# Weighted V of an attention layer: one stationary tile of V high and low parts per head instead of three products per pair of heads

**Trace summary.** How to read it: one execution, slowest core, us unless ns; L and a number is a source line. 1 busy time by engine, 2 the same in 40 slices (tenths; PEclk the granted TensorE clock), 3 DMA queues, 4 the chain that set the end, 5 groups by cost and what they waited for, 6 DMA issues and landing times.

```text
span 545.9 us, 8478 instructions; the slowest of 8 cores (541.3 to 545.9 us)
## 1 busy us (share of the span) xinstructions
PE 522.7 (96%) x3416; PEld 478.9 (88%) x3416; DVE 396.6 (73%) x541; ACT 356.2 (65%) x604; POOL 22.3 (4%) x28
## 2 busy tenths in 40 slices
PE   4989989999999999999999999999999999999994
PEld 4987868899888998889999999999999988888883
DVE  2976567873278634778669799995877739698882
ACT  5936785653666436857456879893565449898851
POOL 1000101000000000000000040000000000000000
PEclk9999999999999999999999999999999969999999
DMA  7802312020221102213069998879888379999941
GB/s 186 293 27 94 126 72 78 0 78 1 79 77 40 40 1 77 78 38 117 1 168 336 337 352 271 276 257 288 268 270 266 86 240 288 328 347 333 321 177 38
DMA packets 27430, 92.11 MB, mean 169 GB/s; under 512 B 3584, under 2 KB 5120, under 8 KB 27392
## 3 DMA queue, kind: packets, MB, share of 16 engines
q1 hardware_dynamic: 27392, 91.57, 51.9%
HBM read 91.04 MB, written 0.52 MB: 168 GB/s over the span
## 4 chain that ended last, share of the span: by engine, by line
PE 57%; DVE 22%; ACT 14%; issue 3%; DMA 2%; SPq 0%; ACTq 0%; DVEq 0%
PE acc L1230 11%; ACT logit L585 7%; DVE w_lob L768 7%; PE acc L1233 4%; PE acc L1143 4%; PE acc L1145 4%; PE acc L1144 4%; DVE w_loa L768 3%; PE acc L1424 3%; PE acc L1425 3%; PE acc L1426 3%; DVE max_tmp L902 3%; PE acc L1459 3%; PE acc L1457 3%; PE acc L1458 3%
## 5 line engine op out<-in xcount | busy, mean ns | idle before, releaser
L768 DVE TENSOR_TENSOR w_lob<-w_rawb,w_hib 128x1024 fp32r<-128x1024 f32 x138 | 163.5, 1231 | 9.4 <-ACT w_hib L495 9.0
L495 ACT ACTIVATE w_hib<-w_rawb 128x1024 fp32r<-128x1024 f32 x138 | 137.3, 1046 | 1.4 <-DMA w_rawb<-in_weights 1.3
L1230 PE MATMUL acc<-h_parts,w_hib 128*128 128x288 f32 x256 | 62.9, 336 | 0.9 <-DVE act_sb L996 0.9
L1230 PE MATMUL acc<-hidden_parts,w_hib 128*128 128x288 f32 x256 | 63.0, 339 | 0.0
L1233 PE MATMUL acc<-hidden_parts,w_lob 128*128 128x144 f32 x256 | 57.8, 231 | 0.0
L1233 PE MATMUL acc<-h_parts,w_lob 128*128 128x144 f32 x256 | 55.4, 236 | 0.6 <-DVE h_parts L982 0.6
L1143 PE MATMUL acc<-w_hia,x_gain_parts 128*128 128x256 f32 x192 | 54.8, 285 | 0.8 <-DVE v_lo L789 0.8
L1144 PE MATMUL acc<-w_hia,x_gain_parts 128*128 128x256 f32 x192 | 54.4, 283 | 0.0
L1145 PE MATMUL acc<-w_loa,x_gain_parts 128*128 128x256 f32 x192 | 54.3, 283 | 0.0
L1158 PE MATMUL acc<-x_gain_parts,w_hia 128*128 128x512 f32 x128 | 50.2, 392 | 2.8 <-DVE v_lo L789 1.5
L1159 PE MATMUL acc<-x_gain_parts,w_hia 128*128 128x512 f32 x128 | 49.9, 390 | 0.0
(11 more groups left out here) (200 smaller groups left out, 1219.2 us busy)
## 6 DMA issues: line engine op xcount, KB each, us to landing
w_rawb<-in_weights SPq DMA_DIRECT2D x138, 512.0 KB, 7.3
w_rawa<-in_weights SPq DMA_DIRECT2D x22, 512.0 KB, 3.6
x_stage<-in_x_t SPq DMA_DIRECT2D x7, 512.0 KB, 10.3
w_vg_raw<-in_w_vg SPq DMA_DIRECT2D x8, 136.0 KB, 9.6
residual<-in_x_own SPq DMA_DIRECT2D x1, 576.0 KB, 4.7
gain_row<-in_gain_out SPq DMA_DIRECT2D x1, 512.0 KB, 9.8
out<-y_nat SPq DMA_DIRECT2D x2, 256.0 KB, 2.2
mask_f<-in_mask SPq DMA_DIRECT2D x1, 288.0 KB, 13.2
```

The source lines that it names most:

```text
L495: act.activation(hi[:, :], raw[:, :], ACT.Copy).then_inc(w_hi, 1)
L768: dve.tensor_tensor(lo[:, :], raw[:, :], hi[:, :].bitcast(F32), ALU.subtract).then_inc(w_lo, 1)
L1230: wide = lambda: pe.matmul(dst[:, 0:Q2], hi[:, w], src[:, k * Q2:(k + 1) * Q2], start=first, stop=last)
```

**Timings so far.**

| | before |
|---|---|
| time, median of 2 runs | 550.79 us (549.17 to 552.42) |
| profiled execution: time, span of the slowest core | 547.68 us, 545.9 us (cores 541.3 to 545.9) |
| PE busy (matmuls) | 522.7 us, 96% |
| DVE busy | 396.6 us, 73% |
| ACT busy | 356.2 us, 65% |
| chain that ended last, by engine | PE 57%, DVE 22%, ACT 14%, issue 3%, DMA 2% |
| stretch 150 to 185 us (pairs 3 and 4): PE, DVE, ACT busy | 34.94, 28.31, 22.31 of 35 us |
| stretch 120 to 150 us (mostly a V projection): PE, DVE, ACT busy | 29.55, 11.51, 13.45 of 30 us |

**Reference program.**

```python
logits = einsum('bqhd,bkhd->bhqk', q_i, k) * scale
logits = logits + (c_i[..., :, None] - cum_t[..., None, :])   # cumulative forget gate
p = softmax(where(mask, logits, NEG_INF), axis=-1)
o = einsum('bhqk,bkhd->bqhd', p, v)                           # the weighted V
h = h + o @ w_o
h = h + square(relu(rmsnorm(h) @ w1)) @ w2
# then layer 1: a pooling mixer and a second such MLP, then a final rmsnorm
```

**Modification.** The high and low parts of V lie side by side for each head, so that one stationary tile of 128 columns holds the 64 high and 64 low columns of one head (high|low for the first, low|high for the second). The moving operand is the low and the high part of that head's probabilities, 2 x 144 columns. One matmul per key tile and head gives four blocks. V high by p low and V high by p high come out on the partitions where the head's output belongs, V low by p high on the other 64; V low by p low is computed and not used. ACT copies the cross block to the right partitions, and DVE adds the three blocks and multiplies by the reciprocal of the row sums. The two heads use two PSUM banks, the row sums go behind them in two matmuls of 144 columns, and the low part of V is taken in two DVE operations per tile. The output projection's banks are taken in another order. Cut to its core:

```diff
@@ ACT
-                act.activation(v_hi[:, t * VQ:(t + 1) * VQ], bank(proj_bank(n), VQ), ACT.Copy,
-                               scale=rstd_col[:, t:t + 1]).then_inc(v_hi_done, 1)
+                act.activation(v_tile(t)[:, :, 0:4:3, :], v_psum(n), ACT.Copy, scale=rstd_col[:, t:t + 1]).then_inc(v_hi_done, 1)
...
+                def cross(pair):
+
+                    act.wait_ge(pv_full, pair + 1)
+                    if pair:
+                        act.wait_ge(o_step, 4 * pair)
+                    for half in range(2):
+                        to, of = slice(half * HD, (half + 1) * HD), slice((1 - half) * HD, (2 - half) * HD)
+                        act.activation(o_cross[to, :], pv_psum(pair, half)[0][of, :], ACT.Copy).then_inc(o_cross_done, 1)
...
                     prob_part(0)
                     prob_part(1)
+                    if p:
+                        cross(p - 1)
                     if p in (2, 4):
                         for t in range(NT):
                             v_part(p // 2, t)
...
                     split_until(FIRST_B + 3)
+                    cross(p - 1)
                     attn_out(p - 1)
                     pack_sums(p)
                     split_until(FIRST_B + 5)
+                    cross(p)
                     attn_out(p)
@@ DVE
-                dve.scalar_tensor_tensor(v_lo[:, c], bank(proj_bank(PROJ["v", q, t]), VQ), rstd_col[:, t:t + 1],
-                                         v_hi[:, c].bitcast(F32), ALU.mult, ALU.subtract).then_inc(v_lo_done, 1)
+                for j in range(2):
+                    v = v_tile(t)[:, j]
+                    op = dve.scalar_tensor_tensor(v[:, 1:3, :], v_psum(PROJ["v", q, t])[:, j], rstd_col[:, t:t + 1],
+                                                  v[:, 0:4:3, :].bitcast(F32), ALU.mult, ALU.subtract)
+                op.then_inc(v_lo_done, 1)
...
+                dve.wait_ge(o_cross_done, 2 * p + 2)
                 for half in range(2):
-                    r, c = slice(half * HD, (half + 1) * HD), slice(half * QN, (half + 1) * QN)
-                    dve.tensor_tensor(o_f32[r, :], bank(PV_BANKS[p])[r, c], row_inv[r, :], ALU.mult).then_inc(o_done, 1)
+                    r = slice(half * HD, (half + 1) * HD)
+                    dve.tensor_tensor(o_f32[r, :], pv_psum(p, half)[1][r, :], o_cross[r, :], ALU.add).then_inc(o_step, 1)
+                for half in range(2):
+                    r = slice(half * HD, (half + 1) * HD)
+                    dve.wait_ge(o_step, 4 * p + 1 + half)
+                    dve.tensor_tensor(o_f32[r, :], pv_psum(p, half)[0][r, :], o_f32[r, :], ALU.add).then_inc(o_step, 1)
+                dve.wait_ge(o_step, 4 * p + 4)
+                dve.tensor_tensor(o_f32[:, :], o_f32[:, :], row_inv[:, :], ALU.mult).then_inc(o_done, 1)
@@ PE
-                    pe.wait_ge(sum_packed, 2 * p)
-                pe.matmul(bank(7, Q2), ones[:, :], sum_tmp[:, 0:Q2], start=True, stop=True).then_inc(sum_full, 1)
+                    pe.wait_ge(o_step, 4 * p if p < PAIRS - 1 else 4 * (p - 1))
+                for half in range(2):
+                    mm = pe.matmul(sum_psum(p, half), ones[:, :], sum_tmp[:, half * QN:(half + 1) * QN], start=True,
+                                   stop=True)
+                mm.then_inc(sum_full, 1)
...
-                    v, q = slice(t * VQ + p % 2 * P, t * VQ + (p % 2 + 1) * P), slice(t * Q2, (t + 1) * Q2)
-                    pe.matmul(out_v, v_hi[:, v], p_hi[p % 2][:, q], start=(t == 0), stop=False)
-                    pe.matmul(out_v, v_lo[:, v], p_hi[p % 2][:, q], start=False, stop=False)
-                    mm = pe.matmul(out_v, v_hi[:, v], p_lo[p % 2][:, q], start=False, stop=(t == NT - 1))
+                    for half in range(2):
+                        v = 2 * t * VQ + (p % 2 * 2 + half) * P
+                        q = t * Q2 + half * QN
+                        mm = pe.matmul(bank(PV_BANKS[p][half], Q2).rearrange("p (h n) -> p h n", h=2), v_parts[:, v:v + P],
+                                       both[:, :, p % 2, q:q + QN], start=(t == 0), stop=(t == NT - 1))
                 mm.then_inc(pv_full, 1)
```

More of the change, by code:

```diff
@@ L159, in build @@
         VK = 80 * KB
-        v_hi = at("v_hi", [P, NT * VQ], F32R, VK)
-        v_lo = at("v_lo", [P, NT * VQ], F32R, VK + 8 * KB)
+        v_parts = at("v_parts", [P, 2 * NT * VQ], F32R, VK)
         k_hi = at("k_hi", [P, T], F32R, VK + 16 * KB)
@@ L173, in build @@
         logit = [at(f"logit{i}", [P, NT * Q2], F32, LP + 9216 * i) for i in range(2)]
-        p_lo = [at(f"p_lo{i}", [P, NT * Q2], F32R, LP + 9216 * i) for i in range(2)]
-        p_hi = [at(f"p_hi{i}", [P, NT * Q2], F32R, LP + 18432 + 9216 * i) for i in range(2)]
+        p_parts = at("p_parts", [P, 4 * NT * Q2], F32R, LP)
+        p_lo, p_hi = ([p_parts[:, (2 * part + i) * NT * Q2:(2 * part + i + 1) * NT * Q2] for i in range(2)] for part in range(2))
         max_tmp = [at(f"max_tmp{i}", [P, NT * Q2 // 2], F32, LP + 18432 + 9216 * i) for i in range(2)]
@@ L185, in build @@
         rstd_row = at("rstd_row", [P, QN], F32, SC + 5760)
+        o_cross = at("attn_out_v_lo", [P, QN], F32, SC + 6336)
         sum_own = at("sum_own", [P, QN], F32, SC + 6912)
@@ L264, in build @@
         pv_full, o_done, o_hi_done, o_lo_done = sem("pv_full"), sem("o_done"), sem("o_hi_done"), sem("o_lo_done")
+        o_cross_done, o_step = sem("o_cross_done"), sem("o_step")
         o_full, dn0_full, z_full = sem("o_full"), sem("dn0_full"), sem("z_full")
@@ L306, in proj_bank, with pv_psum, sum_psum, v_tile @@
             return proj_banks[n]
-        PV_BANKS = [6] * (PAIRS - 1) + [4]
-        O_BANKS, DN0_BANKS = tuple(range(KD)), (6, 7)
+        PV_BANKS = [(6, 7)] * (PAIRS - 1) + [(2, 3)]
+        def pv_psum(p, half):
+            b = bank(PV_BANKS[p][half], Q2)
+            return b[:, QN:Q2], b[:, 0:QN]
+        def sum_psum(p, half):
+            if p < PAIRS - 1:
+                return bank(PV_BANKS[p][half])[:, Q2:Q2 + QN]
+            return bank(4)[:, half * QN:(half + 1) * QN]
+        def v_tile(t):
+            return v_parts[:, 2 * t * VQ:2 * (t + 1) * VQ].rearrange("p (j g c) -> p j g c", g=4, c=HD)
+        def v_psum(n):
+            return bank(proj_bank(n), VQ).rearrange("p (j g c) -> p j g c", g=2, c=HD)
+        O_BANKS, DN0_BANKS = (0, 1, 4, 5, 6, 7, 2, 3), (6, 7)
         O_STAT_BANK, DN0_STAT_BANKS, POOL_STAT_BANK = 7, (4, 5), 5
@@ L595, in pack_sums @@
                         r = slice(half * HD, (half + 1) * HD)
-                        act.activation(sum_own[r, :], bank(7)[r, half * QN:(half + 1) * QN], ACT.Copy).then_inc(sum_packed, 1)
+                        act.activation(sum_own[r, :], sum_psum(pair, half)[r, :], ACT.Copy).then_inc(sum_packed, 1)
+                def cross(pair):
[5 more added lines that the diff above has]
+                        act.activation(o_cross[to, :], pv_psum(pair, half)[0][of, :], ACT.Copy).then_inc(o_cross_done, 1)
                 def attn_out(pair):
-                    act.wait_ge(o_done, 2 * pair + 2)
+                    act.wait_ge(o_done, pair + 1)
                     act.activation(o_t[:, pair * Q2:pair * Q2 + QN], o_f32[:, :], ACT.Copy).then_inc(o_hi_done, 1)
@@ L787, in v_part @@
                 dve.wait_ge(v_hi_done, NT * q + (V0_ORDER.index(t) if q == 0 else t) + 1)
-                c = slice(t * VQ, (t + 1) * VQ)
-                dve.scalar_tensor_tensor(v_lo[:, c], bank(proj_bank(PROJ["v", q, t]), VQ), rstd_col[:, t:t + 1],
-                                         v_hi[:, c].bitcast(F32), ALU.mult, ALU.subtract).then_inc(v_lo_done, 1)
+                for j in range(2):
[3 more added lines that the diff above has]
+                op.then_inc(v_lo_done, 1)
             def k_part(p, c):
@@ L1213, in weighted_values @@
             def weighted_values(p):
-                if PV_BANKS[p] in PV_BANKS[:p]:
-                    pe.wait_ge(o_done, 2 * p)
-                out_v = bank(PV_BANKS[p], Q2)
+                if p < PAIRS - 1:
+                    pe.wait_ge(sum_packed, 2 * p + 2)
+                both = p_parts[:, :].rearrange("p (h i n) -> p h i n", h=2, i=2)
                 for t in range(NT):
```

**Effect.** Run time went up by 2.6%.

The kernel after took 564.72 us (median of 11 runs, 560.3 to 569.87), the kernel before 552.6 us beside it (10 runs, 547.08 to 569.07). The ratio is 1.026, with a 95% interval of 1.021 to 1.031: slower by about 14 us, where 6 were forecast.

A forecast was written before the change was run, and what follows sets the result against it. The prediction took the chain of waits through ACT and DVE, not TensorE, to set the pace between pairs. Its terms, 2.1 + 2.2 + 2.3 = 6.6 us slower, taken as 6, gave 556.5 us, range 552.5 to 560.5.

The forecast's parts named there:

- TensorE does not set the pace: Between the pairs the waits run through ACT, so almost none of TensorE's 8.3 us saving reaches the end.
- The copies on ACT: Two cross copies between probabilities and next scores: 0.6 us in loops 3, 5, 6, perhaps 0.3 after pair 1; about 2.1 us.
- DVE's longer output step ahead of the V projection: Loops of pairs 2 and 4: five DVE operations for two add 1.0 us, split low V 0.1; 2.2 us for both.
- The handover to the output projection: At the end, both last pairs' outputs come later through ACT and DVE: about 2.3 us more.
- The step that failed: Across the pairs, the 8.3 us saved on TensorE were expected to bring almost nothing, with no clock cost counted.
- The rival named: TensorE sets the pace in all eight pairs: 8.3 us gained less 2.3 at the end, about 545 us; no separate chance.

**Why the prediction was right about the direction and wrong about the size.**

**The main cause.** The kernel became slower by 2.6% (ratio 1.026, 1.021 to 1.031) because the change takes work from TensorE, which did not set the pace between the pairs of heads, and adds work to ACT and DVE, which did; and because TensorE, left idle, then ran at half clock for part of the time. Counted to the end of the output projection the loss is 13.4 us (median of cores). On core 2 it is 13.1: 6.7 us from the longer ACT and DVE steps, 4.8 from the half clock and 1.6 from a new wait of the row sums. With eight more matmuls per pair, whose results are overwritten, the ratio fell to 1.018; with the cross copies and adds also taken out, the loss up to there was 2.4 us instead of 10.2.

**TensorE does not set the pace: right.** The claim was that almost none of the 8.3 us saved would reach the end. The kernel before with a third of the weighted V's matmuls left out, and nothing added, ran at 1.000 (0.9975 to 1.0025) of its time. The profile's 96% busy TensorE hid this, since overlapping matmuls look busy while they follow ACT.

**The copies on ACT, forecast at 2.1 us: right.** The claim was that ACT's two cross copies lengthen its path between the pairs in four loops. On core 2 the time from the high part of the probabilities to the next pair's score copies grew by 0.4, 0.6, 0.6 and 0.5 us there, 2.1 us together; the two copies take 0.29 and 0.28 us.

**DVE's longer output step ahead of the V projection, forecast at 2.2 us: right.** On core 2 it moved the projection by 1.1 us in each of the two loops.

**The handover to the output projection, forecast at 2.3 us: right as work, too small as time.** The claim was that the last pairs' outputs come 2.3 us later through ACT's and DVE's programs. ACT's last copy of V and the low part of the last pair's output, on core 2, before and then after:

```profile
275.99 0.47 ACT L510 ACTIVATE v_hi<-acc,rstd_col 128x256 fp32r<-128x256 f32 x1 [2.40 <-PE acc L1145]
285.75 0.31 DVE L890 TENSOR_TENSOR attn_out_parts<-attn_out_f,attn_out_parts 128x144 fp32r<-128x144 f32 x1 [0.39 <-ACT attn_out_parts L600]
```

```profile
283.28 0.47 ACT L529 ACTIVATE v_parts<-acc,rstd_col 128x256 fp32r<-128x256 f32 x1 [2.40 <-PE acc L1185]
295.33 0.31 DVE L930 TENSOR_TENSOR attn_out_parts<-attn_out_f,attn_out_parts 128x144 fp32r<-128x144 f32 x1 [0.39 <-ACT attn_out_parts L627]
```

From start to start, 9.76 us became 12.05: 2.3 more, and the same on all eight cores. But from the end of the last V projection to the end of the output projection the kernel after lost 3.9 us. With TensorE kept busy by thirteen more matmuls per pair, and no stretch at half clock there, it lost 2.3.

**The step that failed: time saved on TensorE was taken to be harmless idle time.** The three terms above measure 6.7 us on core 2 against 6.6 forecast, and nothing of them was hidden. But the sum, cut to 6, had no term for what idle time does to TensorE's clock. TensorE's waits between 80 and 310 us grew from 1.6 to 14.1 us on core 2, and behind a good part of them the granted clock fell from 1.0 to 0.5, from 2.4 to 1.2 GHz: 14 to 20 us at 0.5 per core, none before. The missing term is 4.2 us in the pairs (a loss of 9.6 us up to the end of the last V projection, 5.3 once eight matmuls per pair were added) and 1.6 us at the output projection (3.9, against 2.3 with thirteen), together 5.8 us. On core 2 alone it is 4.8 us: 0.7 us for each of two stretches in the loops, 1.8 for the one from 254.8 to 261.6 us in the last loop, and 1.6 at the output projection. In the last loop core 2 lost 3.4 us, of which 1.6 remained in the run with eight more matmuls, where the clock did not fall.

What half clock costs also shows within one execution of the kernel before with a third of the weighted V's matmuls left out. At the output projection four cores fell to 0.5 for 3.4 us and lost 1.6 us there; the other four, behind waits of the same length, stayed at 1.0 and lost nothing. Cores 1 and 5, in columns as above (matmuls started, in brackets behind the first busy time, and the granted clock):

```profile
285.00:287.00 2.00, 2.00 (x19) 2.00 (x18) 1.97 (x5) 1.37 (x2) 0.00 (x0) 1.00 0.85 293
285.00:287.00 2.00, 2.00 (x13) 2.00 (x11) 1.82 (x4) 1.17 (x2) 0.00 (x0) 0.57 0.97 307
```

The Trainium skill's page "TensorE: Matmul & The Clock Gate", Part 1 (The HAM clock gate), says that a gate passes half or all of the clock's pulses by how busy the engine has lately been, and its section on HAM oscillation that in a kernel waiting for transfers the work behind each wait started at the slow level. The trace agrees on the two levels, with 0.50 and 1.00 in core 2's rows. On where the work starts it agrees in part: behind the gap of 3.3 us at the output projection the clock was at 0.50 within 0.1 us of the first matmul (295.8 us), behind the one of 1.6 us before the scores the work began at 1.00, and the clock fell 1.9 us later.

**A smaller term that was missing: a new wait of the row sums.** They now share PSUM banks with the weighted V, and in the last loop they wait for DVE's output step. The wait is 0.6 us on core 2 of the kernel after, where the scores ahead of it ran at half clock, and 1.1 to 1.3 us in the runs with added matmuls. With the two matmuls in place of one, this place cost 1.5 to 1.7 us in those runs, 1.5 of the 2.4 us left without copies and adds.

**The rival named, that TensorE sets the pace in all eight pairs and the time is about 545 us: wrong**, as the kernel before with a third of the weighted V's matmuls left out shows, at 1.000.

What stays open: from the end of the output projection (a loss of 13.4 us) to the last matmul (15.3) another 1.9 us appear, in stages that the change doesn't touch. There, between 430 and 465 us, the clock stood at 0.5 for 7 to 14 us on cores 0 to 5 after and for 3 to 10 us per core before; no run tested whether that is the reason. Nor does a run tell why the clock fell behind one wait and not behind another of equal length.

**What to carry to other kernels.**

Look for the gap in the chain of waits before trusting a busy share: where ACT's last operation of one step touched its first of the next, a third of the weighted V's matmuls less was worth nothing here (1.000), and the two copies put there cost their whole length (0.6 us). If a change frees an engine that doesn't set the pace, ask what its longer waits do to its clock, and read the granted clock in short stretches behind each wait. Adding idle-time matmuls to the slower kernel is a cheap test for it: if the time falls, the clock was part of the loss.

**What the runs showed that was not expected.**

64 added matmuls of 288 columns with no use made the kernel faster, from a ratio of 1.026 to 1.018. The wait before the fall can be short: on core 2, PE's starts stood 1.6 us apart (94.3 to 95.9 us) and the clock was at 0.5 from 97.8 us, while PE was working again. The same wait doesn't always do it: on core 2, starts 1.8 us apart at 162 us were followed by 0.5 at 166 us and those at 230 us by no fall in their loop, and with eight more matmuls per pair, starts 1.6 to 1.9 us apart were followed by no fall on any core before 290 us.
